# An earlier gelu chunk, another order of splits and scans in the RG-LRU stage, and a split moved behind the first sigmoid of the last mlp

### What is the reference?

```python
def rglru_mixer(h, w_in, conv_w, conv_b, wa, ba, wx, bx, lam, w_out):
    y, u = jnp.split(h @ w_in, [LRU_WIDTH], axis=-1)
    y = jax.nn.gelu(y)
    u_pad = jnp.pad(u, ((0, 0), (CONV_WIDTH - 1, 0), (0, 0)))
    uc = conv_b
    for tap in range(CONV_WIDTH):
        uc = uc + u_pad[:, tap:tap + S, :] * conv_w[tap]
    ub = uc.reshape(B, S, LRU_BLOCKS, LRU_BW)
    r = jax.nn.sigmoid(jnp.einsum('bsnc,ncd->bsnd', ub, wa).reshape(B, S, LRU_WIDTH) + ba)
    ig = jax.nn.sigmoid(jnp.einsum('bsnc,ncd->bsnd', ub, wx).reshape(B, S, LRU_WIDTH) + bx)
    log_a = -LRU_C * r * jax.nn.softplus(-lam)
    a = jnp.exp(log_a)
    b_in = jnp.sqrt(-jnp.expm1(2.0 * log_a)) * (ig * uc)
    _, hs = lax.associative_scan(combine, (a, b_in), axis=1)   # h[t] = a[t] h[t-1] + b_in[t]
    return (hs * y) @ w_out

def swiglu(h, w_in, w_out):
    gate, up = jnp.split(h @ w_in, [D_FF_2], axis=-1)
    return (jax.nn.silu(gate) * up) @ w_out
```

### What does the change do?

The first gelu chunk (122) is moved in the stream ahead of the first gate weights (118), and the splits at the start of the mixer follow. On both engines the split of the first convolved rows (`lru_split(0)`) comes straight behind the convolution. Late in the mixer, the split of chunk 129 moves up on both engines, the fourth scan moves ahead of the third block's low half, and TensorE does part of `lru_down(1, 1)` ahead of `lru_down(2, 0)`. In the last mlp alone (layer 1) chunk 136 is split after the first sigmoid and its products, no longer ahead of them.

```diff
+    MOVED = {**AHEAD, at["g", 0]: at["s", (("lru_w_in", 0), ("lru_w_in", 1)), 8]}
+    ORDER = [j for i in range(len(chunks)) if i not in MOVED.values() for j in ([MOVED[i], i] if i in MOVED else [i])]
...
-            load(122)
+            load(121)
...
-                        split(glu_lead(layer, 1) + 4)
+                        split(glu_lead(layer, 1) + 4 - layer)
...
-            stage("mix1", None, no_wait, "lru_w_in", a_at("lru_w_in", 1024, 512, 8)[1], 118, 121,
+            stage("mix1", None, no_wait, "lru_w_in", a_at("lru_w_in", 1024, 512, 8)[1], 122, 120,
...
-            split(122)
             split(123)
+            lru_split(0)
             lru_tap(1)
-            lru_split(0)
             split(124)
             lru_tap(2)
             lru_gate(0)
             lru_split(1)
             lru_tanh(0)
+            lru_split(2)
             split(125)
-            lru_split(2)
             lru_gate(1)
...
             lru_hidden(1)
+            split(130)
             lru_root(3)
             lru_gelu(2)
-            split(130)
+            lru_gelu(3)
             lru_hidden(2)
-            lru_gelu(3)
-            split(130)
             split(131)
...
-                        split(glu_lead(layer, 1) + 4)
+                        split(glu_lead(layer, 1) + 4 - layer)
...
-            stage("mix1", None, out_done_wait("ffn_out0", 10), 118)
+            stage("mix1", None, out_done_wait("ffn_out0", 10), 122)
...
-            split(121)
+            split(120)
             lru_conv(0)
-            split(122)
             lru_split(0)
+            split(123)
             lru_conv(1)
-            split(123)
+            lru_conv(2)
             lru_split(1)
-            lru_conv(2)
             split(124)
             lru_split(2)
+            split(125)
             lru_conv(3)
-            split(125)
             lru_split(3)
...
             lru_hidden(1)
-            split(129)
+            split(130)
             lru_out(2)
-            split(130)
+            lru_scan(3)
             lru_hidden(2)
-            lru_scan(3)
             lru_out(3)
             split(131)
...
             lru_down(1, 0)
+            lru_down(1, 1, (0,))
             lru_ready(2)
             lru_down(2, 0)
-            lru_down(1, 1, (0,))
             lru_ready(3)
```

More of the change, by code:

```diff
@@ L123, in program @@
     SPARE[at["s", (("lru_w_in", 0), ("lru_w_in", 1)), 8]] = 4
-    ORDER = [j for i in range(len(chunks)) if i not in AHEAD.values() for j in ([AHEAD[i], i] if i in AHEAD else [i])]
+    MOVED = {**AHEAD, at["g", 0]: at["s", (("lru_w_in", 0), ("lru_w_in", 1)), 8]}
+    ORDER = [j for i in range(len(chunks)) if i not in MOVED.values() for j in ([MOVED[i], i] if i in MOVED else [i])]
     NTH = {i: n for n, i in enumerate(ORDER + [len(chunks)])}
```

### Where does the old version spend its time?

How to read it: one execution, slowest core, us unless ns; L and a number is a source line. 1 busy time by engine, 2 the same in 40 slices (tenths; PEclk the granted TensorE clock), 3 DMA queues, 4 the chain that set the end, 5 groups by cost and what they waited for, 6 DMA issues and landing times.

```text
span 981.3 us, 13177 instructions
## 1 busy us (share of the span) xinstructions
PE 966.0 (98%) x5338; PEld 836.6 (85%) x5338; DVE 704.8 (72%) x734; ACT 491.9 (50%) x594; POOL 63.9 (7%) x85
## 2 busy tenths in 40 slices
PE   9999999999999999999999999999999999999997
PEld 8888888878888888997888888888899788888886
DVE  5666657777776676669877766687679868767674
ACT  5667556554543345554445443454369644434342
POOL 0400000002000001015410000000000000000000
PEclk9999999999999999999999999999999999999999
DMA  7664424546655552753225655575244647555531
GB/s 292 217 250 149 159 86 151 215 166 243 228 175 203 207 209 112 255 178 123 87 86 204 247 180 205 177 273 194 83 159 166 212 153 254 175 197 181 193 116 43
DMA packets 28144, 176.76 MB, mean 180 GB/s; under 512 B 3498, under 2 KB 4531, under 8 KB 8499
## 3 DMA queue, kind: packets, MB, share of 16 engines
q1 hardware_dynamic: 27923, 175.83, 50.8%
q10 hardware_dynamic: 160, 0.07, 0.0%
HBM read 174.84 MB, written 1.05 MB: 179 GB/s over the span
## 4 chain that ended last, share of the span: by engine, by line
PE 44%; ACT 4%; DVE 3%; issue 1%; DMA 1%; POOLq 0%; POOL 0%; ACTq 0%; DVEq 0%; SPq 0%
PE ps L1792 14%; PE ps L1795 7%; PE ps L1765 7%; PE ps L1767 7%; PE ps L1766 7%; ACT wH L589 1%; DVE wL L1089 1%; PE ps L1811 1%; PE ps L2182 1%; DMA raw<-w_stream 1%; ACT FF L999 0%; PE ps L2249 0%; ACT FF L1014 0%; DVE RR L1101 0%; ACT L992 0%
## 5 line engine op out<-in xcount | busy, mean ns | idle before, releaser
L1089 DVE TENSOR_TENSOR wL<-raw,wH 128x2048 fp32r<-128x2048 f32 (+2 forms) x155 | 344.6, 2231 | 91.2 <-ACT wH L589 90.9
L589 ACT ACTIVATE wH<-raw 128x2048 fp32r<-128x2048 f32 (+2 forms) x155 | 287.0, 1859 | 108.4 <-PE ps L1795 50.3
L1792 PE MATMUL ps<-aHL,wH 128*128 128x512 f32 x864 | 215.8, 392 | 0.0
L1792 PEld LDWEIGHTS ps<-aHL,wH 128*128 128x128 f32 x864 | 157.2, 189 | 29.4
L1765 PE MATMUL ps<-wL,RR 128*128 128x512 f32 (+1 forms) x384 | 150.3, 391 | 3.3 <-DVE RR L1101 3.3
L1766 PE MATMUL ps<-wH,RR 128*128 128x512 f32 (+1 forms) x384 | 149.1, 388 | 0.0
L1767 PE MATMUL ps<-wH,RR 128*128 128x512 f32 (+1 forms) x384 | 148.9, 388 | 0.0
L1795 PEld LDWEIGHTS ps<-aHL,wL 128*128 128x128 f32 x864 | 117.9, 190 | 8.4
L1795 PE MATMUL ps<-aHL,wL 128*128 128x256 f32 x864 | 120.5, 282 | 0.0
L1765 PE MATMUL ps<-wL,aHL 128*128 128x512 f32 (+2 forms) x296 | 119.0, 402 | 0.2 <-ACT xn L603 0.2
L1767 PE MATMUL ps<-wH,aHL 128*128 128x512 f32 (+2 forms) x296 | 113.9, 385 | 0.0
(11 more groups left out here) (263 smaller groups left out, 1194.2 us busy)
## 6 DMA issues: line engine op xcount, KB each, us to landing
raw<-w_stream SPq DMA_DIRECT2D x152, 1024.0 KB, 4.9
raw<-w_stream SPq DMA_DIRECT2D x6, 512.0 KB, 4.0
FF<-rows_in SPq DMA_DIRECT2D x5, 512.0 KB, 6.3
raw<-w_stream SPq DMA_DIRECT2D x4, 576.0 KB, 5.4
bc<-rows_in SPq DMA_DIRECT2D x4, 512.0 KB, 7.8
xr<-x_in SPq DMA_DIRECT2D x2, 512.0 KB, 4.7
xn<-rows_in SPq DMA_DIRECT2D x1, 1024.0 KB, 4.8
out<-xn SPq DMA_DIRECT2D x4, 256.0 KB, 2.2
```

What stands on the lines that cost most here:

```text
L589: e.activation(weight_slot(i)[0][:, 0:wd], raw[:, slot, 0:wd], ACT.Copy).then_inc(hi, 1)
L1089: e.tensor_tensor(l[:, 0:wd], raw[:, slot, 0:wd], h[:, 0:wd].bitcast(F32), ALU.subtract).then_inc(lo, 1)
L1792: e.matmul(ps[:, b, :], h[:, cs[k]], aHL[:, k].rearrange("p i t -> p (i t)"), start=k == 0, stop=False)
```

### How long did it take before?

| | us |
|---|---|
| median of 3 runs (lowest, highest) | 984.04 (983.55, 985.84) |
| the profiled execution's own time | 983.07 |
| its span in the trace | 981.3 |
| PE busy | 966.0 (98%) |
| DVE busy | 704.8 (72%) |
| ACT busy | 491.9 (50%) |
| q1, share of 16 DMA engines | 50.8% |

### What happened to the run time?

The edit hardly moved the run time (-0.38%).

The changed kernel takes 980.19 us, median of 5 runs (980.09 to 980.43), against 984.04 us (983.55 to 985.84, now over 5 runs): a ratio of 0.9962, 95% interval 0.995 to 0.9975. The prediction was 982.0 us with a range of 980.9 to 983.7 us, so the kernel gained more than the range allowed. The profiled executions differ by less than the medians: 983.07 us for 980.43 us, and spans of 981.3 us for 978.6 us, that is 2.7 us.

What follows compares the result with a forecast made beforehand. The prediction took TensorE to bound the kernel, so only its idle time could be won: 0.3 + 1.1 + 0.6 = 2.0 us off 984.04 us gives 982.0 us, range 980.9 to 983.7 us.

Steps and rivals of the forecast that it cites:

- the wait in the last mlp: TensorE's fourth wait, for the last mlp's first hidden rows: goes with chunk 136 split behind the first sigmoid, 0.6 us.
- VectorE's idle spells of 1.43 us: Late mixer, shortly before the last low half: spells of 0.32 and 1.11 us should close with the split moved up.
- a later ScalarE chain: Mixer: the fourth convolved rows' split waits for a later convolution, so the table-load chain runs about 0.3 us late.
- TensorE's first wait: Mixer, for the first convolved rows: their low half put ahead of a gate chunk's split wins about 0.3 us.
- The mixer's total: Mixer: 0.3 us from the first wait plus a net 1.1 us from the later reordering.
- TensorE's four waits: Between 696 and 820 us TensorE waits for low halves from VectorE, 3.6 us together: the ceiling of the gain.

Runs made afterwards that it cites:

- the mixer's part alone: The whole change in the mixer, with the two lines of the last mlp back as before, against the kernel before: 981.16 us, ratio 0.9975.

### Why the forecast gain was too small

The main cause of the gain is the late reordering in the mixer: the split of chunk 129 moved up, the last scan ahead of the third block's low half, and part of a down product ahead of the third block. Alone it gave a ratio of 0.998 (0.9971 to 0.9989), a median of 980.89 us for 983.46 us, and TensorE started the last block's down product 1.81 us earlier than before, measured from the start of the convolution. The early reordering alone (the gelu chunk and the first convolved rows split earlier, with the convolutions reordered) made the kernel slower, 984.76 us, and the mlp's part alone (chunk 136 split behind the first sigmoid) left the median where it was, 983.23 us, though the wait that it aims at went from the trace. TensorE's part of the late reordering is needed for it: undone in the changed kernel, it let the last down product start 0.79 us later from the same mark.

The forecast was a gain of 2.0 us, all of it idle time of TensorE. The two profiled executions differ by 2.7 us, mainly because the wait in the last mlp was worth about 1.2 us and not 0.6 us. The medians differ by 3.85 us, and the forecast had no term for what varies between executions.

Point by point:

- *The late part closes VectorE's idle spells of 1.43 us, against 0.3 us from a later ScalarE chain: 1.1 us.* The mechanism held and the term was too small: the idle spells closed, ScalarE ran 0.43 us late, and the last low half still came 1.39 us earlier with both parts in, 1.83 us with the late part alone. By the starts of VectorE's instructions the two idle spells were 1.6 us long, not 1.43, and the new order saved 0.2 us more: VectorE used to stand still between the last scan and the product that reads it (2.83 us from the start of that scan's chain to the product), and the third low half now fills that gap (2.63 us to the low half).
- *TensorE's first wait, 0.3 us ahead of the first gate, adds to the sum.* This step failed. The first wait went, but TensorE waits again for the last block, and that time is set by the chain on ScalarE and VectorE. With the early part alone the wait ahead of the third block's down product grew from 0.38 to 1.12 us, and the last down product came 0.35 us later. The mixer's total was forecast at 1.4 us and is 1.45 us in the traces; that the two errors cancel is luck.
- *TensorE's wait ahead of the first down product of the last mlp is 0.6 us.* The size was wrong: it was 1.02 us in the profiled execution, and 0.48 us in another execution with the old mlp order. With the uncounted 0.16 us of the next point it was worth about 1.2 us. It hangs on the load of chunk 136, for which ScalarE waited 3.50 us before and 2.61 us with the mixer's part alone; in that execution TensorE waited only 0.14 us there. The forecast had a row for the total of TensorE's four waits and for the longest of them, and none for this one.
- *The 3.6 us of TensorE's four waits for VectorE are the ceiling of the gain.* This step failed too: the medians came 3.85 us apart. Each wait costs some 0.16 us more than the idle time that the profile shows, and a long wait can cost clock. After the mixer's wait of 1.9 us TensorE's clock fell to its lower level for 3.4 us in the traces of the mlp's part alone and the early part alone; the first of them shows 9 matmuls in 3 us for 14 at full clock. That is up to 1.7 us lost, half of the 3.4. The clock after the wait fell in only some executions: of the 75 of the three kernels with that wait, 20 had a mean clock of 0.997 or less; of the 38 of kernels in which it was shortened, split or filled, none had. Filling it in the kernel with the mlp's part alone, by eight matmuls whose result nobody reads, brought the time from the start of the mixer's last down product to the end from 202.5 to 201.0 us in the traces, and the median from 983.23 to 981.74 us, with no part of the chain earlier. The Trainium skill, *TensorE: Matmul & The Clock Gate*, Part 1: The HAM clock gate, says that the clock gate goes to half speed when the engine has been idle. The trace of the mlp's part alone agrees in that the fall follows an idle wait, with a clock of 0.50 from 780 to 783 us. By the same section the moment at which the clock rises after the start varies between executions of one kernel, as the chip watches a window that runs on its own; two profiled executions that started a microsecond late fit that (eight early transposes in 1.91 us for 1.10 us), and no run here shows whether it also decides when the clock falls.

The parts that can be laid out in the two profiled executions (both at full clock up to the last matmul, and with the same start to 0.06 us) are 1.45 us in the mixer and about 1.2 us around the mlp's wait, together the 2.7 us of the spans. The other 1.1 us between the medians is not in that pair. Three things that the traces show to differ can come through to the end in the kernel before: the clock after the long wait, the load ahead of the first sigmoid, and the start (about 1 us). The changed kernel has neither the long wait nor that load in its way, and its 5 runs lie within 0.34 us; in what shares they make the 1.1 us stays open. Part of it may be luck: by their spans (978.3 to 978.6 us) none of these 5 started late, while some 6 of 11 did with TensorE's old order, which is the same program at the start. The later 53 executions of the kernel before had medians of 983.46 and 983.84 us, so 0.2 to 0.6 us of it lies in which five were drawn first. What decides whether a wait brings the lower clock on stays open as well: a single wait of 2.14 us, made by undoing TensorE's part of the reordering, brought a mean clock of 0.997 or less in only 1 of 11 executions.

### What carries over to other kernels?

Removing a wait from the bounding engine is worth something only if no later wait on the same chain takes it back: sum the chain that ends last, not the waits. Read each wait's own line before pricing it, and count a long one for its idle time and for the clock that it may cost after it; work moved into it that must be done anyhow saves the idle time (0.79 us here for part of a down product). A load that stands in the chain can make the time vary, so look at the spread of the runs and at more than one execution before trusting a term read off a single trace.

### What was not expected of the hardware?

- An idle wait of 1.87 us was followed, 1.15 us after its end, by 3.4 us at the lower of the two clock levels (1.2 for 2.4 GHz); a wait of 1.90 us in the profiled execution of the kernel before, and one of 2.14 us in another kernel, were not.
- Eight matmuls whose result nobody reads, put into a wait, made a kernel faster: by 1.5 us in the median (981.74 for 983.23 us), by 0.7 us in the mean.
- The profiled executions reached the start of the convolution at 717.1 to 718.7 us, and the two latest were of kernels that change nothing ahead of it that the earlier ones don't. In these two, TensorE's matmuls stayed slow for longer at the very start: eight transposes near 7 us took 1.91 us, and 1.10 us in the changed kernel.
